# Ten raw weight slots in two rings, the third expert matrix split a step later, and one load for the token lists

## What was changed

The raw slots become ten. The first two matrices of an expert (the pair) turn in a ring of eight slots, the third in a ring of two. The split slots become five: four for the pairs of two experts and one for third matrices (the last expert's goes to a free pair slot). In step b the third matrix of expert b-1 is split in place of that of b, and in the stream of loads the pair of expert n+4 follows the third matrix of n. Two split slots' worth of memory that the attention's weights still use becomes the two new raw slots, so in layer 1 their first loads wait for the output projection. The token lists come by one load. Some semaphores are shared by both layers.

```diff
-SLOTS = 6
-RAW_SLOTS = 8
+SLOTS = 5
+RAW_SLOTS = 10
...
-    raw = sb("raw", [P, SLOTS * UNIT])
+    raw = sb("raw", [P, 6 * UNIT])
+    with nc.sbuf_tensor("wide", [P, 2 * (SLOTS + 1) * UNIT], F32R) as wide:
+        pass
     split = sb("split", [P, 2 * SLOTS * UNIT], F32R)
+    raw_more = sb("raw_more", [P, 2 * UNIT])
...
+    PAIR_AT = (0, 1, 3, 4, 6, 7, 8, 9)
+    SINGLE_AT = (2, 5)
+
     def weight_unit(b, u):
 
-        k = 3 * (b.c - 3) + u
-        return (k % RAW_SLOTS, k % SLOTS), 3 * b.q + k // RAW_SLOTS + 1
+        if u < 2:
+            k = 2 * (b.c - 3) + u
+            return (PAIR_AT[k % 8], k % 4), 2 * b.q + k // 8 + 1
+        k = b.c - 3
+        split_at = 2 if b.is_last() else 4
+        return (SINGLE_AT[k % 2], split_at), 4 * b.q + k // 2 + 1
...
-            src = table[l].rearrange("(r b a) x -> r b a x", a=16, b=SPREAD)
-            for k in range(SPREAD):
-                sp.dma_start(lists[k:CAP:SPREAD].rearrange("p e k -> p (e k)"),
-                             src[bass.ds(rnd, 1), k].rearrange("r a x -> (r a) x")).then_inc(S[l]["lists"], 16)
+            src = table[l].rearrange("(r b a) x -> r a b x", a=16, b=SPREAD)
+            sp.dma_start(lists[0:CAP].rearrange("p e k -> p (e k)"),
+                         src[bass.ds(rnd, 1)].rearrange("r a b x -> (r a) b x")).then_inc(S[l]["lists"], 16)
...
+                if first_round:
+                    if l:
+                        sp.wait_ge(s_wo, TILES)
+                    pair(step(2), True)
+                    pair(step(1), True)
+                    pair(step(3), True)
+                    one(step(1), 2, True)
+                    store_sums(l, 0)
+                    load_lists(l, 0)
+                    store_sums(l, 1)
+                    one(step(4), 0, True)
+                    store_sums(l, 2)
+                    store_sums(l, 3)
+                    sp.dma_start(tokens, c["tokens"]).then_inc(once["tokens"], 16)
+                    one(step(4), 1, True)
...
+                pair(step(5), first_round)
+                for n in range(2, 8):
+                    whole(step(n))        # third matrix of n, then the pair of n + 4
+                with sp.Fori(1, EXPERTS // 8 - 1) as q:
+                    for r in range(8):
+                        whole(Step(base + q, 4 + r, 8 * q + r))
+                for n in range(EXPERTS - 8, EXPERTS):
+                    if n + 4 < EXPERTS:
+                        whole(step(n))
+                    else:
+                        one(step(n), 2, first_round)
...
             if k == 6:
+                sp.wait_ge(S[0]["tail"], single_tails(Step(0, EXPERTS + 2, EXPERTS - 2), 1))
                 load_par([(par[:, 0, :], bc(i["ln_gain"][0, 1])), (par[:, 1, :], bc(i["ln_bias"][0, 1]))])
...
-            first_expert(1)
             for t in range(1, TILES):
                 tile_hidden_head(l, t)
...
-            first_expert(2)
-            act.wait_ge(s["m2"], TILES)
-            for u in range(3):
+            first_expert(1)
+            for u in range(2):
                 slots, landed = weight_unit(Step(0, 5), u)
                 heads(slots, landed)
...
-                if valid(0) and not split_early(b):
+                if valid(-1) and not b.after(-1).is_last():
+                    n = b.after(-1)
+                    slot, landed = weight_unit(n, 2)
+                    act.wait_ge(s["m2"], n.times(1))
+                    for piece in range(PIECES):
+                        matrix_head(l, slot, landed, piece)
+                if b.is_last():
                     slot, landed = weight_unit(b, 2)
-                    act.wait_ge(s["m2"], b.times(1, -1))
+                    act.wait_ge(s["m1"], b.times(1))
                     for piece in range(PIECES):
                         matrix_head(l, slot, landed, piece)
```

More of the change, by code:

```diff
@@ L68 @@
 UNIT = CHUNKS * FF
-SLOTS = 6
-RAW_SLOTS = 8
+SLOTS = 5
+RAW_SLOTS = 10
+PAIR_SLOTS = 8
 PIECES = 2
@@ L93, in turns, with is_first, is_last @@
         return k * (8 // m) * self.q + k * ((self.c - 4) // m + 1)
+    def is_first(self):
+        return isinstance(self.expert, int) and self.expert == 0
+    def is_last(self):
+        return isinstance(self.expert, int) and self.expert == EXPERTS - 1
     def at(self, n):
@@ L237, in build @@
     wqkv_raw = at(raw, 0, CHUNKS, QKV)
-    wqkv = split[:, :].rearrange("p (s c n) -> p s c n", s=2, c=CHUNKS)
+    wqkv = wide[:, :].rearrange("p (s c n) -> p s c n", s=2, c=CHUNKS)
     wo_raw = at(raw, 0, 3, D)
-    wo = split[:, 4 * UNIT:4 * UNIT + 2 * CHUNKS * D].rearrange("p (s c n) -> p s c n", s=2, c=CHUNKS)
+    wo = wide[:, 4 * UNIT:4 * UNIT + 2 * CHUNKS * D].rearrange("p (s c n) -> p s c n", s=2, c=CHUNKS)
     band_raw = at(raw, 3072, 2 * P)
@@ L249, in build @@
     bo = par[:, 2, :]
-    xT_late = split[:, 10 * UNIT:12 * UNIT].rearrange("p (b s c t) -> p b s c t", b=2, s=2, c=CHUNKS)
+    xT_late = split[:, 6 * UNIT:8 * UNIT].rearrange("p (b s c t) -> p b s c t", b=2, s=2, c=CHUNKS)
     def xT_of(b):
@@ L269, in raw_slot @@
     def raw_slot(slot):
-        if slot < SLOTS:
+        if slot < 6:
             return raw[:, slot * UNIT:(slot + 1) * UNIT]
-        return parf[:, 0:UNIT] if slot == SLOTS else work[:, 864:864 + UNIT]
+        if slot == 6:
+            return parf[:, 0:UNIT]
+        if slot == 7:
+            return work[:, 864:864 + UNIT]
+        return raw_more[:, (slot - 8) * UNIT:(slot - 7) * UNIT]
     def split_slot(slot):
@@ L320, in build @@
     s_moe_const = sem("s_moe_const")
-    per_layer = ("xp", "rows_even", "rows_odd", "logits", "order",
+    per_layer = ("rows_even", "rows_odd", "order",
                  "head", "tail", "xTready", "xhead", "xtail", "m1", "silu", "hidden", "hTready", "hhead",
-                 "htail", "m2", "yout", "entry", "blank", "table", "lists", "index", "over",
+                 "htail", "m2", "yout", "table", "lists", "index", "over",
                  "late_token", "ytail", "combined", "late_out", "summed",
@@ L326, in build @@
     S = [{n: sem(f"s_{n}{l}") for n in per_layer} for l in range(LAYERS)]
-    ONCE = ("tokens", "prob", "chosen", "ranked", "most", "split_over")
+    ONCE = ("xp", "logits", "entry", "blank", "tokens", "prob", "chosen", "ranked", "most", "split_over")
     once = {n: sem(f"s_{n}") for n in ONCE}
@@ L419, in y_bank, with pair_tails, single_tails, tails @@
         return ps_y_last if late(n) and n.expert == EXPERTS - 1 else ps_y
+    PAIR_AT = (0, 1, 3, 4, 6, 7, 8, 9)
+    SINGLE_AT = (2, 5)
     def weight_unit(b, u):
-        k = 3 * (b.c - 3) + u
-        return (k % RAW_SLOTS, k % SLOTS), 3 * b.q + k // RAW_SLOTS + 1
+        if u < 2:
[4 more added lines that the diff above has]
+        return (SINGLE_AT[k % 2], split_at), 4 * b.q + k // 2 + 1
+    def pair_tails(b, u, piece):
+        return b.times(3 * PIECES, (-17 if b.is_first() else -19) + PIECES * u + piece)
+    def single_tails(b, piece):
+        return b.times(3 * PIECES, (-13 if b.is_last() else -9) + piece)
+    def tails(b, u, piece):
+        return pair_tails(b, u, piece) if u < 2 else single_tails(b, piece)
     block = ctx.enter_context(nc.Block())
@@ L478, in experts, with one @@
         def experts(l):
-            def one(b, u):
+            def one(b, u, exact):
                 (slot, _), _ = weight_unit(b, u)
@@ L487, in one @@
                 for piece in range(PIECES):
-                    if not b.at(1) or u == 2:
-                        sp.wait_ge(S[l]["tail"], b.times(3 * PIECES, PIECES * (u - 16) + piece - 1))
+                    if u == 2:
+                        if b.at(1):
+                            sp.wait_ge(S[l]["tail"], 2 * PIECES + piece + 1)
+                        else:
+                            sp.wait_ge(S[l]["tail"], b.times(3 * PIECES, -21 + piece))
+                    elif b.at(3):
+                        sp.wait_ge(S[l]["tail"], PIECES * u + piece + 1)
+                    elif b.at(4) or not exact:
+                        sp.wait_ge(S[l]["tail"], b.times(3 * PIECES, -41 + PIECES * u + piece))
+                    elif not b.before(4):
+                        sp.wait_ge(S[l]["tail"], b.times(3 * PIECES, -43 + PIECES * u + piece))
@@ L490, in one, with pair, step, whole @@
                     expert_matrix(l, b.expert, u, slot, piece)
+            def pair(b, exact):
+                one(b, 0, exact)
+                one(b, 1, exact)
             def one_round(rnd):
                 base = 8 * rnd
-                if isinstance(rnd, int):
-                    for n in range(1, 8):
-                        for u in range(3):
[L497 to L505, removed]
+                first_round = isinstance(rnd, int)
+                def step(n):
+                    return Step(base, 4 + n, n)
+                def whole(b):
+                    one(b, 2, first_round)
+                    pair(b.after(4), first_round)
+                if first_round:
[13 more added lines that the diff above has]
```

(94 more changed lines are left out.)

## The program it belongs to

```python
def _moe(x2, w_router, b_router, w1, w3, w2, ws1, ws3, ws2):
    scores = jax.nn.sigmoid(x2 @ w_router)
    ...   # group-limited top-k: expert, token and gate of each assignment
    def expert_block(args):
        e, toks, gs = args
        xb = x2[toks]
        hb = jax.nn.silu(xb @ w1[e]) * (xb @ w3[e])
        return (hb @ w2[e]) * gs[:, None]
    ...
    routed = jax.ops.segment_sum(yb.reshape(n_rows, -1), row_t, num_segments=t)
    shared = (jax.nn.silu(x2 @ ws1) * (x2 @ ws3)) @ ws2
    return routed + shared

for i in range(2):
    mix = _pool_mixer(x, ...) if i == 0 else _swa_attention(x, ...)
    x = _layer_norm(ALPHA * x + mix, ...)
    x = _layer_norm(ALPHA * x + _moe(x, ...), ...)
```

## Baseline

| | us |
|---|---|
| median of three runs | 1751.6 |
| profiled execution, its own time | 1756.83 |
| its span | 1755.1 |
| TensorE matmul busy | 1585.3 (90%) |
| VectorE busy | 1398.9 (80%) |
| ScalarE busy | 1201.0 (68%) |
| GpSimd busy | 522.2 (30%) |

### Profiler output for the unedited kernel

The page is one execution under the profiler, slowest core; times in us unless marked ns, Lnnn a source line. Parts: engine busy times, 40 slices in busy tenths (PEclk is TensorE's granted clock), DMA queues, the critical chain, the costliest instruction groups (busy, mean ns, idle before and its releaser), DMA issues.

```text
span 1755.1 us, 26097 instructions
## 1 busy us (share of the span) xinstructions
PE 1585.3 (90%) x7868; PEld 1164.3 (66%) x7868; DVE 1398.9 (80%) x2112; ACT 1201.0 (68%) x1580; POOL 522.2 (30%) x501
## 2 busy tenths in 40 slices
PE   7779999999999999979889886999999998999995
PEld 7656766666666666657678774776666665666664
DVE  4858988888888888867577585889888887888886
ACT  4327888888888777761255432888888887877783
POOL 1642333332333333211000054233333322333322
PEclk9789999999999999989879988999999999999998
DMA  6678999999999999971030347899999999999994
GB/s 244 210 227 271 364 362 361 372 370 372 367 359 362 354 358 362 333 249 61 20 113 1 127 146 228 281 365 369 374 368 369 369 360 356 354 354 362 350 330 139
DMA packets 154675, 513.18 MB, mean 292 GB/s; under 512 B 28787, under 2 KB 30643, under 8 KB 154560
## 3 DMA queue, kind: packets, MB, share of 16 engines
q1 hardware_dynamic: 122016, 437.55, 66.8%
q0 software_dynamic: 32576, 74.64, 17.1%
HBM read 485.73 MB, written 59.90 MB: 311 GB/s over the span
## 4 chain that ended last, share of the span: by engine, by line
PE 22%; DMA 17%; DVE 9%; issue 5%; ACT 2%; POOL 1%; SPq 0%; ACTq 0%; POOLq 0%; DVEq 0%
PE psum L1568 16%; DMA raw<-in_expert_w 11%; DVE split L1107 5%; DMA work<-in_expert_w 2%; DMA par<-in_expert_w 2%; PE psum L1574 1%; PE psum L1886 1%; DVE xT L1118 1%; POOL table L660 1%; ACT xT L770 1%; PE psum L1859 1%; PE psum L1810 1%; ACT split L764 1%; PE psum L1873 1%; DVE xn L1291 0%
## 5 line engine op out<-in xcount | busy, mean ns | idle before, releaser
L1568 PE MATMUL psum<-split,xT 128*96 128x512 f32 (+1 forms) x3624 | 886.2, 401 | 12.7 <-DVE xn L1141 4.4
L1568 PEld LDWEIGHTS psum<-split,xT 128*96 128x96 f32 (+1 forms) x3624 | 599.8, 169 | 250.3 <-DVE split L1107 15.7
L1107 DVE TENSOR_TENSOR split<-raw,split 128x1024 fp32r<-128x1024 f32 x588 | 693.9, 1219 | 52.2 <-ACT split L764 50.2
L764 ACT ACTIVATE split<-raw 128x1024 fp32r<-128x1024 f32 x588 | 591.9, 1054 | 81.5 <-DMA raw<-in_expert_w 80.7
L703 POOL DMA_INDIRECT sums<-xn,work x124 | 186.3, 1503 | 770.0 <-ACT xn L913 465.4
L1568 PE MATMUL psum<-split,hT 128*96 128x512 f32 (+1 forms) x1584 | 388.2, 393 | 5.4 <-DVE hT L1128 3.2
L1568 PEld LDWEIGHTS psum<-split,hT 128*96 128x96 f32 (+1 forms) x1584 | 257.4, 163 | 113.7 <-DVE hT L1128 3.8
L1118 DVE TENSOR_TENSOR xT<-psum,xT 128x384 fp32r<-128x384 f32 (+1 forms) x280 | 146.2, 564 | 79.4 <-ACT xT L770 79.0
L913 ACT ACTIVATE xn<-psum,work 96x1024 f32<-96x1024 f32 x124 | 137.6, 1110 | 102.7 <-PE psum L1568 102.1
L770 ACT ACTIVATE xT<-psum 128x768 fp32r<-128x768 f32 (+1 forms) x140 | 115.5, 825 | 85.9 <-PE psum L1574 81.4
L673 POOL COPY work<-work 96x1 int32 (+1 forms) x128 | 126.7, 990 | 0.2
(11 more groups left out here) (167 smaller groups left out, 1220.0 us busy)
## 6 DMA issues: line engine op xcount, KB each, us to landing
raw<-in_expert_w SPq DMA_DIRECT2D x576, 512.0 KB, 13.8
par<-in_expert_w SPq DMA_DIRECT2D x96, 512.0 KB
work<-in_expert_w SPq DMA_DIRECT2D x96, 512.0 KB
raw<-in_shared_w SPq DMA_DIRECT2D x12, 512.0 KB, 6.9
raw<-in_attn_wqkv SPq DMA_DIRECT2D x8, 768.0 KB, 7.6
rows<-work POOLq DMA_DIRECT2D x8, 512.0 KB, 3.3
sums<-xn SPq DMA_DIRECT2D x8, 512.0 KB, 7.3
xn<-sums POOLq DMA_DIRECT2D x8, 512.0 KB, 4.8
```

What stands on the lines that cost most here:

```text
L764: act.activation(split_slot(split_at)[:, 0, cols], raw_slot(raw_at)[:, cols], ACT.Copy).then_inc(S[l]["head"], 1)
L1107: dve.tensor_tensor(w[:, 1, cols], raw_slot(slots[0])[:, cols], w[:, 0, cols].bitcast(F32), ALU.subtract).then_inc(S[l]["tail"], 1)
L1568: mm = pe.matmul(out_ap, stationary(a), moving(b), start=first and k == 0, stop=last and k == len(PASSES) - 1)
```

## On the chip

About level: a run takes 0.49% more time than it did.

| | before | after |
|---|---|---|
| median of five runs, us | 1751.52 (1749.16 to 1753.26) | 1758.8 (1757.35 to 1764.4) |
| ratio to before, 95% interval | | 1.0049 [1.0031, 1.0067] |
| profiled execution, its own time / span, us | 1756.83 / 1755.1 | 1757.35 / 1755.5 |
| first to 62nd scaled expert result, layer 0, us | 612.8 | 616.5 |
| the same, layer 1, us | 611.5 | 615.1 |

The change makes the kernel 7.3 us slower. The spans of the two profiled executions hide this. That of before is 5 us slower than the median of its kernel; that of after is its kernel's fastest. The last line of the table is attention, router and shared expert. In the eight traces of this document it ranges from 329.9 to 338.0 us, the attention code being the same in all. So stages are compared here, and times go by the medians.

A forecast was written before the change was run, and what follows sets the result against it. The weight stream was taken to set the pace through the experts. Terms of -2.7, -2.9 and +5 us gave -0.6 us a layer; with about +1 and -3 us overall, the sum was -3 us: 1748.5 us, between 1738 and 1760.

The forecast's parts named there:

- the refilled DMA hole: Each layer, between 1090 and 1110 us: expert 0's third matrix frees its slot one matrix earlier, filling idle DMA time, -2.9 us.
- the deeper place of the third matrices: End of each layer: the stream's last four matrices are all third ones, so product 63 starts later behind its end, +5 us.
- one issue for the lists: Token list fetch in each layer: one issue instead of six saves 3.1 us, less 0.4 us for longer transfer, -2.7 us.
- the QKV weights behind a later split: On the way to layer 1: norm vectors and part of the QKV weights wait for a later split, about +1 us.
- less splitting ahead of the first step: Ahead of the first step: less work for ScalarE and VectorE may give back 3 us in all.
- The way named for a slower result: Steady part: two third-matrix slots leave splits short of data, 0.1 us in each of 128 steps, 1762 us; slower had chance 0.25.
- order term: End of each layer: pairs four experts ahead leave third matrices last in the stream, delaying product 63, +5 us.

## Afterwards

### Why the forecast of a small gain was wrong

The main cause of the 7.3 us is the order of the weight stream. A pair of expert n+4 is fetched right behind the third matrix of n, so each step waits for a third matrix that lies behind pairs not needed for two steps more. With the pairs three experts ahead instead of four from expert 9 on, and slots, splits and bytes the same, the kernel took 1749.8 us instead of 1758.8 us, which is 0.9992 instead of 1.0049 of the kernel before, with intervals that lie apart. With six list loads in both it was 1754.4 instead of 1759.7 us; the sign agrees, but there the intervals overlap.

The mechanism: until the weights run late, a step takes about 9.5 us; then it takes about 10.4 us, at the pace of the DMA engines, whose share is 1.03 from 1200 to 1680 us. The stock of matrices landed ahead, and how many of them a step needs, decide when. The trace after the change has 3.9 MB more moved at 170 us, and still the waiting begins at the 12th result in layer 0 and the 17th in layer 1, where before the change the steps ran unhindered to the 16th and the 25th. From the first to the 62nd result a layer took 616.5 and 615.1 us against 612.8 and 611.5 us. The Trainium skill, DMA: Bandwidth & Descriptors, Queues, rings and completion order, says that on each DMA engine the descriptors of one ring are consumed in ring order, though a later one may finish its write first. By that a third matrix is taken up only behind the pairs issued ahead of it, and the trace agrees: its landing takes 17 us, and from 1100 to 1700 us ScalarE's 50.2 us of waits for weights are all on the tile with the third matrices' slots (and four slots of pairs), none on the three tiles that hold only pairs.

Point by point:

- The step that failed: the refilled DMA hole was credited in full at -2.9 us a layer, the deeper place of the third matrices was charged +5 us a layer and only to the last four experts, and the two together came to +2.1 us. From the first to the 62nd result a layer lost 3.7 and 3.6 us. The charge was of the right size: with the pairs three ahead the kernel took 9.0 us less (5.2 us less with six list loads), against 10 us in the forecast. It was the credit that failed: in that kernel, with the rings kept and 3.7 MB more moved at 170 us than before the change, a layer takes 613.8 and 613.3 us against 612.8 and 611.5 us, so the refill buys no time.
- The refill itself came, as DMA work. The DMA share in the hole rose from 0.75 and 0.61 to 0.70 and 0.91, and in layer 1 the matrix after which six are left had landed 588.9 us after the first result instead of 592.8 us. But from there to the first product of expert 63 it then took 27.5 us instead of 19.3 us, so +8.2 us where the forecast had +5. In layer 0 this stretch was 21.3 us before and 27.5 us in a second trace of the changed kernel; with the pairs three ahead it was 21.0 and 21.4 us. The stock landed ahead was pairs, and the steps waited for third matrices.
- The place of the loss was missed too. The last 29 steps, results 33 to 62, went about as before (-1.8 us in layer 0, +0.6 us in layer 1); the first 32 lost 5.4 and 3.0 us.
- That one issue for the lists saves 2.7 us in each layer was right by itself: with that edit alone on the kernel before, 1745.7 us against 1751.4 us, 5.7 us in all. Beside the rings the value isn't settled: 0.9 us with the pairs four ahead, where one of the two medians is of five executions 15.5 us apart, and 4.7 us with the pairs three ahead. In layer 0 it gains nothing beside the rings: from the last table write to the first result it is 40.1 us, with six loads 37.6 us. The third gather waits for stores of the shared expert's sums in both, and with one load the product after that wait ran at half clock (7.86 us instead of 5.74 us).
- That the QKV weights behind a later split cost about 1 us was about right: from the last result of layer 0 to the first row statistics of layer 1 it is 12.1 us in both traces of the changed kernel, 10.7 us before and 9.6 us before with one list load.
- That less splitting ahead of the first step may give back 3 us was, for layer 0, too little: with six list loads in both, the rings take the time from the first row statistics to the first result from 118.5 to 111.3 us (113.0 us with the pairs three ahead). In the changed kernel it is 114.0 us. The total doesn't show this gain.
- The way named for a slower result, a shortage in two third-matrix slots all through the steady part, had the right place and the wrong form: nothing is lost in each step. In the stretch of waiting steps, results 33 to 61, a step takes 10.3 to 10.4 us in both kernels.

About 4 us stay open. With three ahead and six list loads the rings cost 4.2 us over before, with three ahead and one list load 4.0 us over the kernel before with that load, where the forecast without its order term had a gain. The later QKV loads are one part, 1 to 2 us; a ring of more than two slots for the third matrices, or three ahead from the first expert on, wasn't tried. Each kernel has one or two traces, whose totals lie up to 8 us from the medians, so the stages can't close the sum.

### What to carry to other kernels

When loads are issued in one queue, count for each step how deep in the stream its last needed transfer lies, and compare that number, not the number of buffers: a deeper prefetch of one operand pushes every other operand back. A stock landed ahead is worth time only if it holds what the next waiting step needs. Whether a term that was measured alone adds to another has to be measured with enough executions: five that lie 15.5 us apart couldn't tell 1 us from 5. And where one stage varies by more than the effect between executions, compare the other stages in the traces and the total by medians.

### What the runs showed of the hardware

The stretch from the last expert result of layer 0 to the first of layer 1 took from 329.9 to 338.0 us in eight executions. The attention itself, the same code in all, took 209.2 to 213.3 us, from the first row statistics behind layer 0's experts to those of the third token tile after the attention. The mean granted clock over this stretch was 0.90 or 0.91 in the five traces with 209.2 to 210.1 us and 0.88 or 0.89 in the three with 212.7 to 213.3 us, TensorE's work being the same 1103 or 1104 matmuls: up to 4 us that no edit of these kernels asked for, and half of the 8 us by which the whole stretch varied.
